# First heads of a recurrent stage in another order, with small products in the wait; weight splits and output units of the merge stage in another order

### What is the reference?

```python
h = rms_norm_2(x, norm_g[l]) * (1.0 + scale[:, None, :]) + shift[:, None, :]
p = h @ w_in[l]
...
y_a = rwkv7_branch(pr, pk, pv, pwd, pad_, ...)          # the recurrent stage
y_b = dsa_branch(q, ckv, qi, ki, wi, ...)
br_a = (y_a * jax.nn.silu(z_a)) @ w_pa[l]               # the merge stage, from here
br_b = (y_b * jax.nn.silu(z_b)) @ w_pb[l]
merged = jax.nn.sigmoid(g_a) * br_a + jax.nn.sigmoid(g_b) * br_b
x = x + gate[:, None, :] * (merged @ w_o[l])
return rms_norm_2(x, final_g)

# rwkv7_branch, what is prepared per head before the scan over the tokens
w_log = -jax.nn.softplus(-(w0 + jnp.tanh(pwd) @ w2)) - 0.5
decay = jnp.exp(-jnp.exp(w_log))
a = jax.nn.sigmoid(a0 + pad_ @ a2)
kk = heads(pk * k_k)
kk = kk / jnp.maximum(jnp.sqrt(jnp.sum(kk * kk, axis=-1, keepdims=True)), 1e-12)
k = pk * (1.0 + (a - 1.0) * k_a)
y = rwkv7_scan(r_h, w_h, k_h, v_h, -kk, kk * a_h)
...
bonus = jnp.sum(r_h * k_h * r_k, axis=-1, keepdims=True) * v_h
```

### Which lines change?

In the recurrent stage, for pair 0 alone: the decay's sigmoid is made on ScalarE (a logarithm and an exponential) instead of VectorE's reciprocal in four pieces; GpSimd's order is changed; ScalarE's last two parts are put behind its first copies of matrices; 26 products of 128 columns are issued behind the product of squares. The load of ScalarE's table moves to the end of the stage before. In the merge stage: three splits run ahead of the gates 1, 3 and 5; the first two output units run together up to their last eighths; each later unit turns the unit before it in its middle, and the first of the two token sums runs within the last unit.

```diff
 # sparse_attention, scalar: at its end
+            nc.scalar.preload_act_table_set(LN_EXP_SET)
 # recurrent
         POOL = ["sq", "ka", "k", "l_after", "am", "km", "bhm", "khm", "rt", "bonus"]
+        POOL0 = ["sq", "ka", "am", "k", "km", "rt", "l_after", "bhm", "khm", "bonus"]
...
+        SCAL0 = ["kq", "e_w", "ln_w", "sig_w", "e_a", "ln_a", "sig_a", "ln_s", "inv_s", "e_before", "e_neg", "dwc", "e_l",
+                 "e_after", "r_weighted"]
...
+        VECT0 = ["floor", "scan", "l_before", "kk", "b", "bm", "bonus"]
...
             prepare(0, "first")
             prepare(0, "squares")
+            idle_products(nc, T, ps_c[:, 0:P], 26)
...
                 if name == "rt":
+                    pool.wait_ge(s_es, scaled(p, "e_l"))
...
-            for name in POOL:
+            for name in POOL0:
                 prepare(0, name)
...
         def _(act):
-            nc.scalar.preload_act_table_set(LN_EXP_SET)
...
                     e(t[0][:, :], ps_e[:, :], ACT.Exp, scale=-1.0, bias=vec[:, W0, p:p + 1])
+                    if p == 0:
+                        act.wait_ge(s_es, scaled(0, "e_w"))
+                        e(t[0][:, :], t[0][:, :], ACT.Ln, bias=T.ones[:, 0:1])
+                        act.wait_ge(s_es, scaled(0, "ln_w"))
+                        e(t[0][:, :], t[0][:, :], ACT.Exp, scale=-1.0)
...
-            for x in ("first", "sigma0", "root", "before", "whole", "after", "weighted"):
+            for x in ("first", "sigma0", "root", "before", "whole"):
                 prepare(0, x)
             for p in range(NP):
                 for i in range(NS):
+                    if p == 0 and i == 1:
+                        prepare(0, "after")
+                        prepare(0, "weighted")
...
                 if part == "scan":
-                    dve.wait_ge(s_ev, veced(p, "sig_w"))
-                    dve.wait_ge(s_piece, (SIG - 1) * (p + 1))
+                    if p:
+                        dve.wait_ge(s_ev, veced(p, "sig_w"))
+                        dve.wait_ge(s_piece, (SIG - 1) * p)
+                    else:
+                        dve.wait_ge(s_es, scaled(p, "sig_w"))
...
-            for x in ("sigma0", "sigma1", "sigma2", "root", "sigma3", "scan", "kk", "b", "bm"):
+            for x in ("root", "scan", "kk", "b", "bm"):
                 prepare(0, x)
 # merge
+        AHEAD = {1: SPLIT + RING, 3: SPLIT + RING + 1, 5: SPLIT + RING + 2}
+        own_place = lambda b, n: last_use[b] == n and ZU < b < len(blocks) - RING and b + RING not in AHEAD.values()
 # merge, tensor
-                for k in ks:
+                def product(n, k):
+                    kind, _, b, ks, (rh, rl) = plan[n]
                     if kind == "out":
                         pe.wait_ge(s_ml, k + 1)
-                    mm = split_product(nc, ps[n % BANKS][:, :], high(b)[:, k, :], low(b)[:, k, :],
-                                       rh[:, k, :], rl[:, k, :], k == ks[0], k == ks[-1])
+                    return split_product(nc, ps[n % BANKS][:, :], high(b)[:, k, :], low(b)[:, k, :],
+                                         rh[:, k, :], rl[:, k, :], k == ks[0], k == ks[-1])
+
+                if kind == "out" and j < 2:
+                    for k in range(KT - 1):
+                        product(n, k)
+                    if j == 0:
+                        continue
+                    product(n - 1, KT - 1).then_inc(s_proj, 1)
+                    mm = product(n, KT - 1)
+                else:
+                    for k in ks:
+                        mm = product(n, k)
+                        if kind == "out" and k == 4:
+                            turn(j - 1)
+                            if j == KT - 1:
+                                sum_tokens(T.rn[:, :], KT - 2, True)
                 mm.then_inc(s_proj, 1)
-                if kind == "out" and j:
+                if kind == "out" and j == 1:
                     turn(j - 1)
             turn(KT - 1)
-            sum_tokens(T.rn[:, :], KT - 2, True)
             sum_tokens(sq[:, (KT - 1) % 2, :], KT - 1, False)
 # merge, scalar (gpsimd the same with split_low)
             for n, (kind, j, b, *_) in enumerate(plan):
+                if n in AHEAD:
+                    split_high(AHEAD[n])
...
-                if last_use[b] == n and ZU < b < len(blocks) - RING:
+                if own_place(b, n):
                     split_high(b + RING)
 # merge, vector: out units
+                    if j >= 2:
+                        keep_token_major(j - 1)
                     product_done(dve, n)
...
-                    if j >= 2:
+                    if 2 <= j < KT - 1:
                         add_square(nc, dve, T, sq, s_sq, s_acc, j - 1)
-                    if j:
-                        keep_token_major(j - 1)
+                    if j == KT - 2:
+                        add_square(nc, dve, T, sq, s_sq, s_acc, j)
+                    if j == 1:
+                        keep_token_major(0)
```

More of the change, by code:

```diff
@@ L2534, in recurrent @@
         POOL = ["sq", "ka", "k", "l_after", "am", "km", "bhm", "khm", "rt", "bonus"]
-        pooled = lambda p, name: len(POOL) * p + POOL.index(name) + 1
+        POOL0 = ["sq", "ka", "am", "k", "km", "rt", "l_after", "bhm", "khm", "bonus"]
+        pooled = lambda p, name: len(POOL) * p + (POOL if p else POOL0).index(name) + 1
         SCAL = ["kq", "e_w", "e_a", "ln_a", "sig_a", "ln_s", "inv_s", "e_before", "e_neg", "dwc", "e_l", "e_after",
                 "r_weighted"]
-        scaled = lambda p, name: len(SCAL) * p + SCAL.index(name) + 1
+        SCAL0 = ["kq", "e_w", "ln_w", "sig_w", "e_a", "ln_a", "sig_a", "ln_s", "inv_s", "e_before", "e_neg", "dwc", "e_l",
+                 "e_after", "r_weighted"]
+        scaled = lambda p, name: (len(SCAL0) + len(SCAL) * (p - 1) + SCAL.index(name) if p else SCAL0.index(name)) + 1
         VECT = ["one_w", "floor", "sig_w", "scan", "l_before", "kk", "b", "bm", "bonus"]
-        veced = lambda p, name: len(VECT) * p + VECT.index(name) + 1
+        VECT0 = ["floor", "scan", "l_before", "kk", "b", "bm", "bonus"]
+        veced = lambda p, name: (len(VECT0) + len(VECT) * (p - 1) + VECT.index(name) if p else VECT0.index(name)) + 1
         PROD = ["w", "a", "ss", "bonus"]
@@ L3350, in _ @@
             for n, (kind, j, b, *_) in enumerate(plan):
+                if n in AHEAD:
+                    split_low(AHEAD[n])
                 if kind == "z" and n:
@@ L3362, in _ @@
                     m = (n - 8) // 4
-                    if last_use[b] == n and ZU <= b < len(blocks) - RING:
+                    if own_place(b, n):
                         split_low(b + RING)
@@ L3368, in _ @@
                         merged_low(m)
-                elif last_use[b] == n and ZU < b < len(blocks) - RING:
+                elif own_place(b, n):
                     split_low(b + RING)
```

### What does the profiler show before the change?

One profiled execution on the slowest core, in us unless ns is written; L12 is line 12 of the kernel. 1 busy time (PEld: TensorE's weight loads), 2 busy tenths in 40 slices (PEclk: granted clock), 3 DMA queues, 4 the chain that ended last, 5 costly groups with the idle time before them and its releaser, 6 DMA issues. The chain is left out here.

```text
span 1607.8 us, 29940 instructions
## 1 busy us (share of the span) xinstructions
PE 1533.4 (95%) x11686; PEld 1231.4 (77%) x11686; DVE 811.4 (50%) x1938; ACT 771.7 (48%) x1556; POOL 775.8 (48%) x474
## 2 busy tenths in 40 slices
PE   7999999999999999999999999999968989999997
PEld 5888787888888788777777776677757876778876
DVE  5145445454545456444454324397457653354535
ACT  4553636354453643456665633346754432542222
POOL 4734536262534533366546443237667540466641
PEclk9999999999999999999999999999979999999999
DMA  6423223241413221454543115232010000333331
GB/s 152 126 71 101 71 78 99 63 122 44 117 50 99 71 77 53 92 169 137 142 144 115 53 53 158 53 73 66 1 30 3 3 23 22 92 98 99 92 92 53
DMA packets 239125, 131.00 MB, mean 81 GB/s; under 512 B 28646, under 2 KB 233518, under 8 KB 238968
## 3 DMA queue, kind: packets, MB, share of 16 engines
q1 hardware_dynamic: 231448, 114.09, 25.8%
q10 hardware_dynamic: 7536, 14.98, 3.3%
HBM read 126.62 MB, written 2.43 MB: 80 GB/s over the span
## 5 line engine op out<-in xcount | busy, mean ns | idle before, releaser
L1612 POOL TENSOR_TENSOR w_low<-a_w_raw,w_high 128x1024 fp32r<-128x1024 f32 x70 | 173.2, 2475 | 56.4 <-ACT w_high L1499 56.4
L321 PE MATMUL a_proj<-h_low,w_high 128*128 128x512 f32 x488 | 196.3, 402 | 1.2 <-POOL h_low L1630 1.2
L323 PE MATMUL a_proj<-h_high,w_high 128*128 128x512 f32 x488 | 192.0, 393 | 0.0
L322 PE MATMUL a_proj<-h_high,w_low 128*128 128x512 f32 x488 | 191.2, 392 | 0.0
L1625 POOL TENSOR_TENSOR a_sq_low<-a_sq,a_sq_high 128x512 fp32r<-128x512 f32 x48 | 62.9, 1310 | 247.4 <-ACT a_sq_high L1523 247.4
L907 POOL TENSOR_TENSOR w_low<-b_w_raw,w_high 128x1024 fp32r<-128x1024 f32 x40 | 100.4, 2511 | 96.6 <-ACT w_high L741 96.6
L321 PE MATMUL b_proj<-h_low,w_high 128*128 128x512 f32 x288 | 116.9, 406 | 1.4 <-POOL h_low L946 0.8
L323 PE MATMUL b_proj<-h_high,w_high 128*128 128x512 f32 x288 | 113.7, 395 | 0.0
L322 PE MATMUL b_proj<-h_high,w_low 128*128 128x512 f32 x288 | 113.2, 393 | 0.0
L321 PEld LDWEIGHTS a_proj<-h_low,w_high 128*128 128x128 f32 x488 | 91.7, 188 | 23.9 <-issue 1.4
L323 PEld LDWEIGHTS a_proj<-h_high,w_high 128*128 128x128 f32 x488 | 91.7, 188 | 20.7
(11 more groups left out here) (552 smaller groups left out, 4176.7 us busy)
## 6 DMA issues: line engine op xcount, KB each, us to landing
a_w_raw<-in_a_w_in_dram SPq DMA_DIRECT2D x78, 512.0 KB, 3.8
b_w_raw<-in_b_w_in_dram SPq DMA_DIRECT2D x30, 512.0 KB, 4.2
b_ada_w<-in_ada_w_dram ACTq DMA_DIRECT2D x24, 512.0 KB, 3.8
f_wt<-in_w_in_dram SPq DMA_DIRECT2D x18, 512.0 KB, 3.8
sparse_w_raw<-in_w_in_dram SPq DMA_DIRECT2D x17, 512.0 KB, 3.9
a_bias<-scr_a SPq DMA_DIRECT2D x32, 128.0 KB
a_w_raw<-in_a_w_out_dram SPq DMA_DIRECT2D x8, 512.0 KB, 4.2
b_w_raw<-in_b_w_out_dram SPq DMA_DIRECT2D x8, 512.0 KB, 4.2
```

Source lines behind the costliest of these rows:

```text
L321: nc.tensor.matmul(out, lh, rl, start=first, stop=False)
L322: nc.tensor.matmul(out, ll, rh, start=False, stop=False)
L323: return nc.tensor.matmul(out, lh, rh, start=False, stop=last)
L1612: nc.gpsimd.tensor_tensor(low(slot_of(b)), raw[:, n % RAW, :, :], high(slot_of(b)), ALU.subtract).then_inc(s_wl, 1)
```

### How fast was the old version?

| What | Value |
| --- | --- |
| Median of 3 runs | 1612.22 us (1608.44 to 1614.98) |
| Profiled execution: its own time, its span | 1609.59 us, 1607.8 us |
| Busy share TensorE, VectorE, ScalarE, GpSimd | 95%, 50%, 48%, 48% |
| Recurrent stage, first product to first product of merge | 1174.9 to 1383.4 us |
| TensorE busy, granted clock, 1178 to 1188 us | 2.05 of 10 us, 0.50 |
| VectorE, GpSimd busy, 1188 to 1200 us | 5.62, 11.92 of 12 us |
| A product of 512 columns in merge | 0.39 us; 0.63 us behind its two waits |
| TensorE busy, 1420 to 1500 us | 80.00 of 80 us |

### Did it help?

About level: a run takes 0.47% less time than it did.

| | Before | After |
| --- | --- | --- |
| Median, 8 runs each | 1611.35 us | 1603.91 us |
| Ratio to before | | 0.9953, 95% interval 0.9941 to 0.9965 |
| Profiled execution: its own time, its span | 1609.59, 1607.8 us | 1604.29, 1602.5 us |

The change takes 7.4 us off, 0.47%. That matters here: in the stages ahead of the recurrent one no kernel of this study changes anything but the load of ScalarE's table at their end, and yet their last VectorE operation starts between 1173.31 and 1181.26 us in the eight traces, so the position of a row, or the span alone, compares nothing.

The account below looks back on a forecast made before the run. TensorE, busy 95% of the span, was taken to set the end, so only its few waits could be won back. Gains of 1 + 3.5 + 3.9 + 1.1 = 9.5 us gave 1602.7 us, range 1597.5 to 1608.0.

Parts of the forecast that it names:

- The 8.1 us wait for `bm`: Recurrent start: kk and bm some 3 us earlier, but GpSimd's last product, bonus, ending at about the same moment.
- the predicted 1 us: Recurrent start: the gain left after GpSimd's work on k and l_after moves behind am, 1 us.
- A new wait at the first branch product: Merge start: early splits delay ScalarE's z gates by about 2 us; new wait about 2.5 us, net gain 3.5, not 7.3.
- the output units and the end: Last two terms: 3.9 us at the first output units and 1.1 us at the end.
- the first two units: First output units: the 2.17 us wait for merged_low goes, with 1.7 us of slow products; 3.9 us gained.
- a token sum taken out of the tail: End of the kernel: one of two token sums, 1.05 us with its wait, leaves the tail; 1.1 us gained.
- sum of 9.5 us: Whole kernel: recurrent start 1, merge start 3.5, first output units 3.9 and end 1.1 us, giving 1602.7 us.
- The likeliest class: Whole kernel: faster by over 0.5%, given 0.58; within 0.5% had 0.38, slower 0.04.

### Why was the prediction right, and where it missed?

The main cause of the outcome: the merge stage lost two waits of TensorE, 4.87 us for a gate's low part and 2.17 us for the last merged tile, with the slow products behind them, and took on a new one of 2.52 us. The merge stage as changed, with the recurrent stage as before, took 1604.32 us, a ratio of 0.9957 to the kernel before, against 0.9953 for the whole change; the recurrent stage as changed, with the merge stage as before, had 0.9991, with an interval that holds 1. In the traces the merge stage is 6.2 us shorter, the sum of its four stretches (-4.93, -1.87, +1.74, -1.11).

**The 8.1 us wait for `bm` is no prize.** TensorE waited so long for `bm`, the last array that the first matrices need. The prediction held that `bm` would come some 3 us earlier, that GpSimd's row of work behind it would grow by as much, and that 1 us would be left. The mechanism was right, the size a little high: counted from the last VectorE operation of the stage before, `bm` came 1.76 us earlier, `bonus`, the last of GpSimd's row, 1.14 us later, and the second pair of heads 0.6 us later. From `bm` to `bonus` it is 9.33 to 9.35 us in all five traces with the new order and 6.43 to 6.44 in the three with the old. With the old order put back on GpSimd and ScalarE, `bm` came 1.16 us later than with the change and the second pair 1.16 us earlier.

What is left of the stage, 1.69 us in the trace of the change, scatters from +0.1 to -2.7 us in five traces of the same code and can't be called a gain of the order, so that the predicted 1 us is neither shown nor refuted. Much of the scatter is one wait of TensorE, of 0.94 to 2.18 us, near the end of the stage: it is as long as a VectorE subtraction plus 0.26 us, and the subtraction grows with the time that it runs beside a split of weights on GpSimd. One cost was overlooked: the table load, moved to the end of the stage before, holds that stage's end, and the next starts 0.56 to 0.57 us later in all six traces that have it there.

The new order also keeps one product of VectorE from running beside GpSimd: `kk` took 1.53 us beside GpSimd's `l_after` before, and 0.68 us after, with GpSimd idle.

```profile
1184.17 1.53 DVE L3036 TENSOR_TENSOR r_t<-r_t 128x512 f32<-128x512 f32 x1
```

```profile
1185.81 0.68 DVE L3053 TENSOR_TENSOR r_t<-r_t 128x512 f32<-128x512 f32 x1
```

The Trainium skill's page "SBUF — State Buffer", section "Who interferes with whom", says that a VectorE instruction with two SBUF inputs contends with a GpSimd instruction that reads SBUF. The traces agree: `l_after` took 1.54 us beside `kk` and 1.23 us in its new place, and with GpSimd's old order put back `kk` took 1.76 us beside it. Part of this is lost again one row earlier, where `l_before` took 1.09 us beside GpSimd's `ka`, against 0.69 before. The time so saved lies on the engine that does not set the pace here.

**A new wait at the first branch product.** The prediction had 2.5 us of new wait and 3.5 us of net gain instead of 7.3; the trace has 2.52 us of wait, and 4.93 us won at the branch, less 1.6 us of slow products behind it (the stretch from there to the second output unit is 134.20 us, and 132.56 in a kernel where they stayed fast): 3.3 us. The reason was right too: weight splits put early in ScalarE's list delay its chain of gates, which ends in the operand that the branch product needs. That slow products follow such a wait was part luck: in another kernel they did not, behind 2.51 us. What cost most was not the splits' own work (1.06 us each) but a hole: the split ahead of the second gate waited 2.33 us for a product to free its slot. With the first split alone moved one product later the hole went on to the second (1.72 us) and the branch still waited 2.2 us; with all three one product later, and so with the same work, no split waited, the branch wait was gone, and the branch product came 2.45 us sooner behind the stage's first product than with the change. That kernel took 1600.51 us, a ratio of 0.9932, whose interval (0.9911 to 0.9953) overlaps that of the change.

**The step that failed is the output units and the end.** The prediction counted 3.9 us for the first two units and 1.1 us for a token sum taken out of the tail, 5.0 us; the traces give 2.9 (3.51 won up to the second unit without the slow products just named, 1.74 lost on the way to the last, 1.11 won behind it). The 3.9 was right in kind and 0.4 too high: the 2.17 us wait went, and with it 1.3 us of slow products, not 1.7.

The rest is cost that the prediction left out. The sum was not taken out, it was moved onto an engine without a gap: within the last unit, where TensorE is busy throughout, it made the unit 0.87 us longer (6.80 instead of 5.93), and the tail became 1.11 us shorter, 0.24 us net. The third unit grew by 0.87 us too (6.78 instead of 5.91): since each unit now turns the one before it in its own middle, two turns fall between the second unit and the third, and the first of them, which has to follow the second unit's last product closely, waits 0.69 us for VectorE. Neither cost was in the sum. With the last turn but one and the first sum put behind the last product, where TensorE stands idle for 1.37 us, the last unit took 5.45 us, the stretch from the second unit to the last was 1.34 us shorter than with the change, and the tail grew by nothing; that kernel took 1601.87 us, a ratio of 0.9936 (0.9918 to 0.9953).

So the sum of 9.5 us was 2 us too large at the end; 7.4 us were measured. The likeliest class, faster by over 0.5%, was missed by little (0.47%); the range, 1597.5 to 1608.0 us, holds the time.

### What carries over to other kernels?

Work that is moved from a tail into a loop has been saved only if the engine it goes to has a gap there; look for the idle time in the tail itself first. A split or copy that is put earlier takes its wait with it: ask which product frees its slot, and put it no earlier in its engine's list than that product ends. Before shortening a long wait of the busiest engine, follow what comes behind it: if another engine's row of work ends at the same moment as before, the wait only changes its name. Where a profile names nothing that ended a wait, look for the engine that wrote the operand, and for what stands ahead of that write in its list.

### What did the runs show of the hardware?

Granted clock and busy time of each engine in two stretches of after, the 26 products and the first matrices behind them:

```profile
1181.90:1188.40 6.50, 6.44 (x28) 5.73 (x26) 5.36 (x6) 5.15 (x10) 2.75 (x3) 0.50 0.12 33
1189.00:1195.00 6.00, 5.95 (x111) 5.99 (x113) 2.84 (x6) 1.96 (x4) 5.18 (x5) 0.50 0.01 3
```

By its rows TensorE was busy for 6.44 of 6.50 us, and the granted clock, the third number from the right, stayed at 0.50, the lower level of 1.2 GHz, there and in the matrices behind. The first group of matrices took 1.97 us with and without the products. The Trainium skill's page "TensorE: Matmul & The Clock Gate", section "What's actually happening", says that activity releases the throttle. In this trace the 6.44 us of busy rows ran out at the lower level, and so they did in all six kernels that have the products; the upper level came only among the matrices behind.

How soon it came differs. Behind the start of the first matrices the granted clock rose after 5.5 us in the two kernels without the products, after 6.0 and 5.5 us in the change and with GpSimd's old order, and after 3.8 to 5.0 us in the other four with them. So the products may do something that the trace of the change does not show; no run left them out, and it was not tried.

A wait of TensorE for a late operand did not always cost clock: behind 2.52 (in two kernels) and 2.20 us of wait at the first branch product the next products took 0.63 us, behind 2.51 and 1.71 us, in two other kernels, 0.39 us.

A wait that the profile puts down to `issue` can still have an operand at its end. In all eight traces TensorE stood still for 0.94 to 2.18 us at one place of the recurrent stage. Before, and then after:

```profile
1321.73 2.35 POOL L2879 TENSOR_TENSOR merge_w_low<-next_w_raw,merge_w_high 128x1024 fp32r<-128x1024 f32 x1
...
1322.70 1.92 DVE L3112 TENSOR_TENSOR Y<-Y,r_gn 128x512 f32<-128x512 f32 x1
...
1324.65 0.63 ACT L2974 ACTIVATE r_gn<-Y 128x512 f32<-128x512 f32 x1 [2.54 <-DVE Y L3112]
...
1325.19 0.36 ACT L2946 ACTIVATE r_z<-z 128x256 f32<-128x256 f32 x1
...
1325.65 0.68 PE L2675 MATMUL z<-r_z,r_xt 64*64 64x64 f32 x16 [2.18 <-issue]
```

```profile
1325.91 0.77 DVE L3129 TENSOR_TENSOR Y<-Y,r_gn 128x512 f32<-128x512 f32 x1
...
1326.71 0.63 ACT L2985 ACTIVATE r_gn<-Y 128x512 f32<-128x512 f32 x1 [1.39 <-DVE Y L3129]
...
1327.25 0.37 ACT L2957 ACTIVATE r_z<-z 128x256 f32<-128x256 f32 x1
...
1327.71 0.94 PE L2680 MATMUL z<-r_z,r_xt 64*64 64x64 f32 x15 [1.03 <-issue]
...
1330.08 1.12 PE L2746 MATMUL r_g<-r_gn,consts 128*128 128x512 f32 x2
```

TensorE's operand `r_z` is ScalarE's, and ScalarE stands ahead of it in a square of the group norm, which waits for VectorE's subtraction on `Y`. Each trace has the same chain: TensorE goes on 0.10 us behind the end of `r_z`, and the wait is 0.25 to 0.26 us longer than the subtraction. The subtraction took 0.68 us with 0.09 us of it beside GpSimd's low split of weights, and 1.92 us with 1.37 us beside it. Behind the four longest of these waits, 1.56 to 2.18 us, the next group-norm products ran at the lower clock (2.07 us for the two, against 1.12). Wait and products together differ by up to 2.2 us between the traces, and that is more than the recurrent stage's share of the gain. That the wait goes when the split is moved, or the square, was not tried.
